# Hybrid diffusion step on one core: the first modulation chunk ahead of the squares' sum, the first weight split in halves, a later load of the second weight

**Trace summary.** How to read it: one execution, slowest core, us unless ns; L and a number is a source line. 1 busy time by engine, 2 the same in 40 slices (tenths; PEclk the granted TensorE clock), 3 DMA queues, 4 the chain that set the end, 5 groups by cost and what they waited for, 6 DMA issues and landing times.

```text
span 1018.7 us, 15861 instructions
## 1 busy us (share of the span) xinstructions
PE 991.9 (97%) x6296; PEld 913.7 (90%) x6296; DVE 726.8 (71%) x1240; ACT 454.7 (45%) x741; POOL 102.1 (10%) x99
## 2 busy tenths in 40 slices
PE   8999999999999999999999999999999999999997
PEld 4798894789999999999999889567999999999997
DVE  5697878878888879647678887896889655554332
ACT  3466556456333333343335665545543333334332
POOL 0003333003000000000001333300200000000100
PEclk9999999999999999999999999999999999999999
DMA  9842246225454554254442234441544333323331
GB/s 384 356 180 99 90 161 228 112 77 224 179 210 169 203 207 186 106 180 179 157 170 84 73 107 183 154 187 42 194 169 174 123 123 124 125 85 114 126 129 62
DMA packets 30969, 158.79 MB, mean 156 GB/s; under 512 B 3456, under 2 KB 4416, under 8 KB 20416
## 3 DMA queue, kind: packets, MB, share of 16 engines
q1 hardware_dynamic: 29184, 145.96, 39.2%
q10 hardware_dynamic: 1728, 12.06, 2.8%
HBM read 155.48 MB, written 2.52 MB: 155 GB/s over the span
## 4 chain that ended last, share of the span: by engine, by line
PE 85%; DVE 8%; ACT 3%; DMA 2%; issue 1%; POOL 0%; SPq 0%; DVEq 0%; POOLq 0%; ACTq 0%
PE ps L542 17%; PE ps L544 17%; PE ps L543 17%; PE ps L535 8%; PE ps L536 8%; PE ps L537 8%; DMA adas<-wada_dram 2%; DVE wlo L1476 2%; DVE v L1661 1%; PE ps L571 1%; PE ps L629 1%; ACT whi L1138 1%; PE ps L1005 1%; PE ps L984 1%; PE ps L803 1%
## 5 line engine op out<-in xcount | busy, mean ns | idle before, releaser
L542 PE MATMUL ps<-h_hi,whi 128*128 128x388 f32 x1040 | 355.7, 342 | 3.1 <-DVE wlo L1476 2.2
L544 PE MATMUL ps<-h_hi,wlo 128*128 128x386 f32 x1040 | 351.6, 338 | 0.0
L543 PE MATMUL ps<-h_lo,whi 128*128 128x384 f32 x1040 | 350.8, 337 | 0.0
L1476 DVE TENSOR_TENSOR wlo<-stage,whi 128x2048 fp32r<-128x2048 f32 (+2 forms) x106 | 219.6, 2072 | 104.0 <-ACT whi L1138 102.9
L1138 ACT ACTIVATE whi<-stage 128x2048 fp32r<-128x2048 f32 (+2 forms) x106 | 184.4, 1740 | 205.1 <-PE ps L544 129.2
L542 PEld LDWEIGHTS ps<-h_hi,whi 128*128 128x128 f32 x1040 | 195.3, 188 | 8.5 <-issue 7.3
L543 PEld LDWEIGHTS ps<-h_lo,whi 128*128 128x128 f32 x1040 | 196.3, 189 | 0.3
L544 PEld LDWEIGHTS ps<-h_hi,wlo 128*128 128x128 f32 x1040 | 195.3, 188 | 0.0
L535 PE MATMUL ps<-hid_hi,whi 128*128 128x384 f32 x352 | 118.4, 336 | 0.0
L537 PE MATMUL ps<-hid_hi,wlo 128*128 128x384 f32 x352 | 118.3, 336 | 0.0
L536 PE MATMUL ps<-hid_lo,whi 128*128 128x384 f32 x352 | 118.3, 336 | 0.0
(11 more groups left out here) (327 smaller groups left out, 1268.5 us busy)
## 6 DMA issues: line engine op xcount, KB each, us to landing
stage<-wf_dram SPq DMA_DIRECT2D x44, 1024.0 KB, 4.8
adas<-wada_dram SPq DMA_DIRECT2D x80, 512.0 KB, 5.7
stage<-wf_dram SPq DMA_DIRECT2D x32, 704.0 KB, 4.1
stage<-win_dram SPq DMA_DIRECT2D x18, 1024.0 KB, 4.8
stage<-wout_dram SPq DMA_DIRECT2D x8, 1024.0 KB, 5.9
adaf<-wada_dram ACTq DMA_DIRECT2D x6, 1024.0 KB, 15.3
small<-small_dram SPq DMA_DIRECT2D x2, 1202.5 KB, 10.9
stage<-win_dram ACTq DMA_DIRECT2D x2, 1024.0 KB, 13.6
```

The source lines that it names most:

```text
L542: mm(ps[0:rows, b, 0:TW], ah, row[:, 0:TW], start=(k == 0), stop=False)
L543: mm(ps[0:rows, b, 0:T], ah, low, start=False, stop=False)
L544: return mm(ps[0:rows, b, 0:TB], al, row[:, 0:TB], start=False, stop=(k == KD - 1))
L1476: tt(wlo[:, g % 2, 0:width], stage[:, g % 2, 0:width], whi[:, g % 2, 0:width].bitcast(F32), ALU.subtract)\
```

**Starting point.**

| | before |
|---|---|
| median of 3 runs, us | 1020.54 (1019.2 to 1022.15) |
| the profiled execution's own time, us | 1020.91 |
| its span in the trace, us | 1018.7 |
| TensorE busy | 991.9 us, 97% |
| VectorE busy | 726.8 us, 71% |
| ScalarE busy | 454.7 us, 45% |
| mean granted TensorE clock | 0.998 |

**Computes.**

```python
def _modulation(cond, w_ada, b_ada):
    m = jax.nn.silu(cond) @ w_ada + b_ada
    return jnp.split(m[:, None, :], 6, axis=-1)

def _layer(x, cond, lp, ctx, rope):
    sh1, sc1, g1, sh2, sc2, g2 = _modulation(cond, lp['w_ada'], lp['b_ada'])
    h = _rmsnorm(x, lp['norm1_w']) * (1 + sc1) + sh1
    u = h @ lp['w_in']          # three head groups read columns of u
    ...
    x = x + g1 * (mix @ lp['w_out'])
    h2 = _rmsnorm(x, lp['norm2_w']) * (1 + sc2) + sh2
    a, gt = jnp.split(h2 @ lp['ffn_w1'], 2, axis=-1)
    x = x + g2 * ((jax.nn.silu(a) * gt) @ lp['ffn_w2'])
```

**Patch.** TensorE: ten matmuls on zeros instead of eight at the start; chunks 0 and 1 of the modulation no longer stand behind the four products of the squares' sum, which take the places of the four matmuls on zeros around the chunks. The second weight block (`win_tile(0, 1, k)`) starts after the first is through all 8 tiles, where four of its tiles were mixed in from m = 5 on. VectorE: the low part of the first weight block is made in two halves, the first ahead of `ada0_taken(0)`, the second after `modulated(0)`; the second block's low part moves from m = 3 to m = 5. ScalarE: `rstd` moves from before the tiles to after tile 1, the second block's high part from m = 2 to m = 4. Loads: the second weight block after chunk 5 instead of chunk 3; `small` and the rest of `const` after chunk 7 instead of after chunks 4 and 6.

```diff
--- before.py
+++ after.py
@@ -468,9 +468,8 @@
                 if L:
                     load_win(L, 1)
                 if L == 0:
-                    sp.wait_ge(ada0_in[4], 16)
+                    sp.wait_ge(ada0_in[KD - 1], 16)
                     sp.dma_start(small[:], small_d[0]).then_inc(small_in, 16)
-                    sp.wait_ge(ada0_in[6], 16)
                     sp.dma_start(const[:, EARLY:CONSTW], const_d[:, EARLY:CONSTW]).then_inc(rest_in, 16)
                 if L == 0:
                     for k in ADA_BESIDE[0]:
@@ -629,13 +628,13 @@
                     mm(ps[:, 2, 0:T], upad[:, 0, 0:P], upad[:, 1, 0:T], start=True, stop=True)
 
             pe.wait_ge(zeroed, 2)
-            idle_products(8)
+            idle_products(10)
             pe.wait_ge(const_in, 16)
-            for k in range(KD // 2):
+            pe.wait_ge(cond_ready, 1)
+
+            def sum_pair(k):
                 pe.wait_ge(sq0_pairs, k + 1)
-                last = mm(ps[:, 7, 0:T], ones, sq[:, k, :], start=(k == 0), stop=(k == KD // 2 - 1))
-            last.then_inc(ms_ready, 1)
-            pe.wait_ge(cond_ready, 1)
+                return mm(ps[:, 7, 0:T], ones, sq[:, k, :], start=(k == 0), stop=(k == KD // 2 - 1))
 
             def ada0_chunk(m):
 
@@ -672,16 +671,13 @@
 
             for m in range(2):
                 ada0_chunk(m)
-                idle_products(1)
+                sum_pair(2 * m)
                 ada0_sum(m)
-                idle_products(1)
+                last = sum_pair(2 * m + 1)
+            last.then_inc(ms_ready, 1)
             for m in range(KD):
                 if m + 2 < KD:
                     ada0_chunk(m + 2)
-                if m >= 5:
-                    if m == 5:
-                        w_ready(0, 1)
-                    win_tile(0, 1, m - 5)
                 if m == 0:
                     pe.wait_ge(dt_split, 1)
                     w_ready(0, 0)
@@ -689,10 +685,11 @@
                 win_tile(0, 0, m)
                 if m + 2 < KD:
                     ada0_sum(m + 2)
-            win_tile(0, 1, 3)
-            turn_dt(0)
-            for k in range(4, KD):
+            w_ready(0, 1)
+            for k in range(KD):
                 win_tile(0, 1, k)
+                if k == 3:
+                    turn_dt(0)
 
             for L in range(DEPTH):
                 if L:
@@ -1186,7 +1183,7 @@
             act.dma_start(stage[:, 0, :], win_d[0]).then_inc(stage_in[0], 16)
             for m in range(KD):
                 act.dma_start(ada0[m], wada0_d[m].rearrange("p (k n) -> p k n", k=KD)).then_inc(ada0_in[m], 16)
-                if m == 3:
+                if m == 5:
                     act.dma_start(stage[:, 1, :], win_d[1]).then_inc(stage_in[1], 16)
             act.wait_ge(const_in, 16)
             act.wait_ge(zeroed, 1)
@@ -1196,14 +1193,15 @@
                 f(sq[:, k, :], x[:, k, :], ACT.Square).then_inc(sq0_ready, 1)
             use_exp_and_ln()
             split_hi(0, 0)
-            rstd(1, ps[:, 7:8, 0:T], 1, 1.0 / D)
             split_dt(0)
             act.wait_ge(x_in0, 16)
             for m in range(KD):
                 act.wait_ge(fact0, m + 1)
                 f(h_hi[:, m, T:TB], modl[:, m, :], ACT.Copy).then_inc(shift_hi, 1)
                 scaled_high(m, 8)
-                if m == 2:
+                if m == 1:
+                    rstd(1, ps[:, 7:8, 0:T], 1, 1.0 / D)
+                if m == 4:
                     split_hi(0, 1)
 
             for L in range(DEPTH):
@@ -1614,17 +1612,24 @@
                 tt(h_hi[:, m, TB:TW], modl[:, m, :], h_hi[:, m, T:TB].bitcast(F32), ALU.subtract)
                 scaled_low(m + 1, m, 8)
 
+            def first_low(a):
+
+                part = slice(a * BLK // 2, (a + 1) * BLK // 2)
+                dve.wait_ge(w_hi, 1)
+                return tt(wlo[:, 0, part], stage[:, 0, part], whi[:, 0, part].bitcast(F32), ALU.subtract)
+
+            first_low(0)
             ada0_taken(0)
-            split_lo(0, 0)
-            ada0_taken(1)
+            split_dt(0)
             for m in range(KD):
                 modulated(m)
                 if m == 0:
-                    split_dt(0)
+                    first_low(1).then_inc(w_split, 1)
+                    ada0_taken(1)
                 block_low(m)
                 if m == 1:
                     rstd(1, ps[:, 7:8, 0:T], 1, 1.0 / D)
-                if m == 3:
+                if m == 5:
                     split_lo(0, 1)
                 if m + 2 < KD:
                     ada0_taken(m + 2)
```

**Estimate beforehand.** TensorE was taken to bound the prologue. +0.6 + 2.4 - 0.6 = +2.4 us at the second block's end, with about 1 us perhaps given back later, led to 1022 us, range 1018.8 to 1024.5.

**After the run.** The edit hardly moved the run time (+0.41%).

| | before | after |
|---|---|---|
| median, us (18 runs each) | 1020.95 (1019.20 to 1027.14) | 1025.01 (1022.98 to 1030.01) |
| mean, us | 1021.50 | 1025.39 |
| the profiled execution's own time, us | 1020.91 | 1023.00 |
| its span, us | 1018.7 | 1021.2 |

The ratio is 1.0041, with a 95% interval of 1.0029 to 1.0052: the kernel became slower by 0.4%, some 4 us. The profiled execution after is one of its fastest; its span is only 2.5 us longer than that of the one before.

What follows compares the result with a forecast made beforehand.

Steps and rivals of the forecast that it cites:

- TensorE as the bound: Prologue, first 52.9 us: TensorE idle only 5.1 us, so little more than 1 us winnable; any new wait lost in full.
- The low weight's first half ahead of the copy of chunk 0: VectorE, prologue: copy at about 16.3 us instead of 15.43, chunk 2 at about 20.8 instead of 20.16; 0.6 us lost.
- Shorter waits between 21 and 38 us: TensorE, prologue: waits of about 1.3 us in this stretch shrink to some 0.7 us, counted as -0.6 us.
- The wait before tile 6, behind the second weight's low part on VectorE: TensorE waits about 2 us before tile 6 and 0.4 us before tile 7, counted as +2.4 us.
- The sum to the end of the second block: End of the second weight block: +0.6 + 2.4 - 0.6 = +2.4 us.
- The give-back: After the second block: VectorE's earlier start on the first block's results may give back about 1 us.
- The range's upper end, 1024.5 us: Whole kernel: 1024.5 us, clearly slower; chance of slower 0.19.
- The slower case: Prologue: waits before tiles 6 and 7 add up and nothing is given back, ending at 1024.5 us; chance of slower 0.19.

Runs made afterwards that it cites:

- the front alone: Kernel before with ten matmuls on zeros, chunks ahead of the squares' products, first low weight in halves, later `rstd`: 1021.75 us, ratio 1.0007.
- the second weight's part alone: Kernel before with the second weight loaded after chunk 5, split after tiles 4 and 5, its block unmixed, small inputs after chunk 7: 1022.97 us, ratio 1.0019.
- changed, second split put back: Changed kernel with the second weight's high part again made after tile 2 and its low part after tile 3: 1022.79 us, ratio 1.0017.
- changed, both holds moved: Changed kernel with the second weight's split back at tiles 2 and 3, first low weight's first half behind the copy of chunk 0: 1023.17 us, ratio 1.0021.

**Why the prediction was wrong.**

**The measured sum.** For each kernel, (1 - mean clock) x span, averaged over its runs, is an estimate of the time lost to the clock; the rest of the mean time is what is left at full clock. As a test, the changed kernel's runs at 0.998 and 0.990 differ by 7.0 us, where the estimate gives 8.2. The estimate also counts the end of each execution, where TensorE has no work: 0.8 to 1.9 us in the profiles, and all of it in the kernel before. So only differences between rows count. The waits are those of one profiled execution each, behind the first wait; where a wait was filled, the filled time isn't counted.

| kernel | TensorE's waits in the prologue, us | mean clock | lost to the clock, us | the rest, us |
|---|---|---|---|---|
| before (35 runs / 23 runs) | 1.3 | 0.9978 / 0.9983 | 2.2 / 1.8 | 1019.6 / 1019.8 |
| the front alone | 3.1 | 0.9972 | 2.8 | 1019.7 |
| the second weight's part alone | 2.5 | 0.9968 | 3.3 | 1020.4 |
| changed | 4.2 | 0.9953 | 4.8 | 1020.6 |
| changed, wait before tile 6 filled | 3.5 | 0.9962 | 3.9 | 1020.5 |
| changed, both long waits filled | 2.0 | 0.9975 | 2.6 | 1021.5 |
| changed, second split put back | 4.7 | 0.9978 | 2.2 | 1021.1 |
| changed, both holds moved | 5.5 | 0.9982 | 1.9 | 1021.8 |

The main cause of the slowdown is that VectorE's new order makes TensorE wait in the prologue, and that after these waits TensorE runs in some stretches at half its clock. Of the 3.9 us in the mean, by the estimate some 2.6 to 3.0 are lost to the clock (4.8 us against 1.8 to 2.2), and 0.8 to 1.0 are left at full clock. That the waits bring the clock down is shown by filling them: two matmuls on zeros in each of the two long waits, with nothing else touched, raised the mean clock from 0.9953 to 0.9975, and the ratio to the kernel before fell from 1.0041 (1.0029 to 1.0052) to 1.0014 (1.0002 to 1.0026). The one profiled execution of the changed kernel shows a single such stretch, of 3.6 us; where the clock falls in the slower ones wasn't seen. VectorE's order is not all of it: with both of its holds moved out of the way, the mean clock was that of the kernel before (0.9982), and yet the kernel took 1023.17 us, with more and shorter waits, 5.5 us in all. That loss comes from the rest of the change, of which the late load of the second weight and its block no longer mixed in are the suspects.

**TensorE as the bound: right, but a wait was priced at its own length alone.** The prediction said that every new wait on TensorE is lost in full. The wait total rose from 1.3 to 4.2 us, and the work behind the second weight block began 3.4 us later, 1.6 us of them through the lower clock.

**The low weight's first half ahead of the copy of chunk 0: right.** Forecast was a copy at about 16.3 us and chunk 2 at 20.8; they came at 16.32 and 21.02. Shorter waits between 21 and 38 us, 1.3 to 0.7 us, were to give this back; they did, and chunk 7 started 0.16 us earlier than before. With this front of the change alone the kernel took 1021.75 us against 1021.47, which is no measured difference.

**The wait before tile 6, behind the second weight's low part on VectorE: right, a little too large.** Forecast were 2 us, and 0.4 before tile 7; measured were 0.31 us before the turn of chunk 7 and 1.37 us before tile 6.

**The sum to the end of the second block: wrong by the clock.** This is the step that failed. Forecast +2.4 us, measured +3.4. The sum priced TensorE's products at one rate and so put the clock at nothing, without a reason. Behind the 1.37 us wait the granted clock was 0.53 for 3.6 us, which cost 1.6 us; without it the forecast would have been some 0.7 us too large. Over all runs the cost of the clock is larger still, 2.6 to 3.0 us by the estimate.

**The give-back: right in size, by luck.** Forecast was about 1 us from VectorE's earlier start on the first block's results; measured were 0.9 us in the profiled executions. But behind the second block TensorE's waits for VectorE stayed as they were (2.2 us for low weights, 1.8 us for `ew`, both before and after); what shrank is its waits for loads of `adas`, from 3.2 to 2.1 us.

**The range's upper end, 1024.5 us: wrong by the same step.** The slower case added up waits alone, at full clock; its named terms, +0.6 and +2.4 us with nothing given back, reach 1023.5 us from 1020.5, and the rest up to 1024.5 was not worked out. By the rest at full clock the changed kernel is 1 us over the kernel before, inside the forecast. But the mean clock differs from run to run, and by it the median run lost more than the profiled one. The trace of the kernel before showed no such price: its granted clock is 1.00 up to its last product, with waits of at most 0.4 us in the prologue behind the first and of at most 1.2 us later. So it held no case of the longer waits that the change brought, and the price could not be read from it.

**What stays open.** The two parts of the change alone lose about 0.6 and 1.0 us more to the clock than the kernel before, and the whole change 2.6: more than the sum, but with 11 to 18 runs each that isn't certain. Which of the two waits costs the clock is not settled either: with the split alone put back, the wait of 1.8 us stayed and the mean clock was 0.9978 as before, while with the wait before tile 6 filled it was only 0.9962. Nor is it shown how much of the rest is the late load of the second weight and how much the block no longer mixed in.

**What to carry to other kernels.**

Where TensorE is busy almost without a break, price a new wait on it twice: once for the wait, and once for the clock, which may fall behind it (here 1.6 us for one such fall). Ask of each step put earlier in an in-order queue what the engine would have done while that step waits for its input; and where a producer paces TensorE tile by tile, independent products mixed in may serve as a reserve, which no run here tried alone. One profiled execution can hide a good part of such a loss, here 1.4 of 3.9 us: read the mean clock of all runs beside it, and look in the trace at whether a lower clock falls on work or on the idle end.

**What the runs showed of the hardware.**

The clock fell behind TensorE's waits of 1.37 us (changed kernel), 1.85 us (wait before tile 6 filled) and 2.25 us (both filled, a wait for a load); it did not fall behind 1.81 us in the same profile of the changed kernel, nor behind 1.36 us with the second weight's part alone, 1.79 us with the front alone, 1.83 us with the split put back, or 1.84 us (a wait for a load) with both of VectorE's holds moved. So of the eight waits of 1.3 us or more behind the first products, in all eight profiles, three had a fall of the clock behind them: a wait of about the same length costs its own length in one place or execution and about 1.6 us more in another, and its length alone doesn't tell which. The kernel before, too, had a run at 0.994, of 1026.10 us; its median clock was 0.998. The Trainium skill (TensorE: Matmul & The Clock Gate, "HAM oscillation — how this bites in real kernels") tells of a TensorE clock that falls behind waits for loads. The 2.25 us wait is such a case; the 1.37 and 1.85 us waits, on VectorE, show that it can fall behind a wait for another engine too.

Once TensorE has no work left, the clock falls as well and costs nothing: in the kernel before it was 0.74 over the last 6.5 us.
